# Twelve products with two attention steps ahead, in place of six with one, beside the sparse attention

**Trace summary.** How to read it: one execution, slowest core, us unless ns; L and a number is a source line. 1 busy time by engine, 2 the same in 40 slices (tenths; PEclk the granted TensorE clock), 3 DMA queues, 4 the chain that set the end, 5 groups by cost and what they waited for, 6 DMA issues and landing times.

```text
span 1068.6 us, 14209 instructions
## 1 busy us (share of the span) xinstructions
PE 1053.1 (99%) x5440; PEld 834.3 (78%) x5440; DVE 492.6 (46%) x1035; ACT 456.1 (43%) x785; POOL 399.2 (37%) x300
## 2 busy tenths in 40 slices
PE   8999999999999999999999999999999999999997
PEld 6777776867678876788777888888888888888886
DVE  4754798675671515998588235230000000032434
ACT  6455657676663424323366423342222122233532
POOL 3644530001023342545100154533544444465671
PEclk9999999999999999999999999999999999999999
DMA  8632221111123232233221223223232232323231
GB/s 285 194 98 80 79 74 46 40 41 41 40 74 122 53 99 79 79 102 96 79 79 40 79 79 112 86 79 118 79 114 83 91 105 86 110 79 99 84 113 79
DMA packets 83667, 96.09 MB, mean 90 GB/s; under 512 B 8089, under 2 KB 68722, under 8 KB 83610
## 3 DMA queue, kind: packets, MB, share of 16 engines
q1 hardware_dynamic: 83050, 93.20, 27.7%
q0 software_dynamic: 560, 2.12, 0.6%
HBM read 93.20 MB, written 2.12 MB: 89 GB/s over the span
## 4 chain that ended last, share of the span: by engine, by line
PE 90%; DVE 5%; ACT 2%; SPq 1%; issue 1%; DMA 0%; POOL 0%; DVEq 0%; ACTq 0%
PE bank L1731 54%; PE bank L2022 22%; PE bank L1776 4%; PE bank L1807 3%; PE bank L1848 3%; DVE L L1395 1%; PE bank L1824 1%; PE bank L2003 1%; PE bank L1881 1%; DVE L L1445 1%; SPq L945 1%; PE bank L1958 1%; ACT L L1187 0%; PE bank L1758 0%; DVE w_lo L1613 0%
## 5 line engine op out<-in xcount | busy, mean ns | idle before, releaser
L1012 POOL TENSOR_TENSOR w_lo<-raw,w_hi 128x512 fp32r<-128x512 f32 (+1 forms) x190 | 267.1, 1436 | 442.8 <-ACT w_hi L1072 430.2
L1731 PE MATMUL bank<-h_hi,w_hi 128*128 128x512 f32 (+1 forms) x584 | 235.0, 402 | 2.1 <-DVE h_lo L1655 1.6
L1731 PE MATMUL bank<-h_hi,w_lo 128*128 128x512 f32 (+1 forms) x584 | 228.3, 391 | 0.0
L1731 PE MATMUL bank<-h_lo,w_hi 128*128 128x512 f32 (+1 forms) x584 | 228.0, 390 | 0.0
L1072 ACT ACTIVATE w_hi<-raw 128x512 fp32r<-128x512 f32 (+3 forms) x94 | 112.1, 1222 | 120.5 <-PE bank L1731 116.9
L1050 POOL TENSOR_TENSOR w_lo<-raw,w_hi 128x512 fp32r<-128x512 f32 x88 | 110.7, 1290 | 133.9 <-ACT w_hi L1281 67.0
L2022 PE MATMUL bank<-h_hi,w_hi 128*128 128x512 f32 x352 | 137.2, 390 | 0.9 <-DVE h_lo L1655 0.9
L1731 PEld LDWEIGHTS bank<-h_hi,w_hi 128*128 128x128 f32 (+1 forms) x584 | 109.3, 187 | 35.7 <-issue 8.5
L2022 PE MATMUL bank<-h_hi,w_lo 128*128 128x512 f32 x352 | 137.1, 390 | 0.0
L2022 PE MATMUL bank<-h_lo,w_hi 128*128 128x512 f32 x352 | 137.1, 390 | 0.0
L1731 PE MATMUL bank<-w_hi,h_hi 128*128 128x512 f32 x336 | 131.1, 390 | 0.0
(11 more groups left out here) (192 smaller groups left out, 1220.8 us busy)
## 6 DMA issues: line engine op xcount, KB each, us to landing
raw<-in_w_in SPq DMA_DIRECT2D x30, 1024.0 KB, 5.3
raw<-in_w_ffn_gate SPq DMA_DIRECT2D x11, 1024.0 KB, 5.3
raw<-in_w_ffn_up SPq DMA_DIRECT2D x11, 1024.0 KB, 5.4
raw<-in_w_out SPq DMA_DIRECT2D x8, 1024.0 KB, 5.0
raw<-in_w_ffn_down SPq DMA_DIRECT2D x8, 1024.0 KB, 5.0
pool<-in_cmp_w SPq DMA_DIRECT2D x4, 1024.0 KB, 9.3
raw<-in_w_in SPq DMA_DIRECT2D x6, 512.0 KB, 5.5
raw<-in_w_ffn_down SPq DMA_DIRECT2D x4, 768.0 KB, 4.5
```

Of the source, the lines that this page charges most:

```text
L1012: nc.gpsimd.tensor_tensor(w_lo[:, u.n % 2, cols], raw[:, u.n % 2, cols], w_hi[:, u.n % 2, cols].bitcast(F32), ALU.subtract).then_inc(lo_do ...
L1731: ins = mm(bank[t.bank][0:t.m, :], stationary, moving, start=s and p == 0, stop=e and p == 2, skip_group_check=u.token)
```

**Starting point.**

| what | value |
|---|---|
| median of 3 runs | 1070.03 us (1069.95 to 1070.61) |
| the profiled execution's own time | 1070.45 us |
| its span | 1068.6 us |
| TensorE matmul busy | 1053.1 us (99%) |
| VectorE busy | 492.6 us (46%) |
| ScalarE busy | 456.1 us (43%) |
| granted TensorE clock, mean | 0.999 |

**Task.**

```python
proj = h @ w_in[layer]
dq, dk, dv, dz, nq, nkv, nz, ng = jnp.split(proj, IN_SPLITS, axis=-1)
o_diff = diff_attention(dq, dk, dv, lam, diff_slopes)
o_diff = rms_norm(o_diff, diff_subln_g[layer]) * (1.0 - lam_init) * jax.nn.silu(dz)
o_cmp, p_cmp = compressed_attention(nq, kc, vc)
o_slc = selected_attention(nq, k_slc, nkv[3], sel_idx, nsa_slopes)
o_win = window_attention(nq, k_win, nkv[5], nsa_slopes)
o_nsa = (g[0] * o_cmp + g[1] * o_slc + g[2] * o_win) * jax.nn.silu(nz)
x = x + jnp.concatenate([o_diff, o_nsa], axis=-1) @ w_out[layer]
...
p = jax.nn.softmax(s, axis=-1)      # in each of the attentions
```

**Modification.** The three units (`nz_u[1:] + z_u`) are projected with `size` 4, so in 12 pieces of twelve products where there were 24 of six. Ahead of pieces 1 to 4 stands one step each, as before; ahead of each of pieces 5 to 12 stand two. Both plans have placed 20 steps when the projection ends. The norm of the other attention's output is spread over piece numbers, which are halved with it. In the unchanged `split_ahead`, `size` 4 picks other delays for the splitting of the next unit's weights: with pieces of twelve the high parts come after 0, 0, 1, 1 and the low parts after 1, 2, 3, 3 pieces, where with pieces of six they came after 0, 1, 2, 3 and 2, 3, 4, 5.

```diff
         emit("diff_norm", m=0)
         for m in range(1, 6):
-            later(2 * m, lambda m=m: emit("diff_norm", m=m))
-
-    project(nz_u[1:] + z_u, RING2, 2, ahead("nsa", 24, 4))
+            later(m, lambda m=m: emit("diff_norm", m=m))
+
+    pairs_of_steps = [0]
+
+    def two_ahead():
+
+        pairs_of_steps[0] += 1
+        n = pairs_of_steps[0]
+        attend("nsa", max(2 * n - 4, min(n, 4)) - step_at["nsa"])
+
+    project(nz_u[1:] + z_u, RING2, 4, two_ahead)
     flush()
```

**Outcome.** The edit hardly moved the run time (+0.32%).

| | before | after |
|---|---|---|
| median | 1069.75 us (1069.7 to 1070.61, 7 runs) | 1073.36 us (1072.96 to 1073.87, 7 runs) |
| ratio to before, 95% interval | | 1.0032 [1.0023, 1.0042] |
| profiled execution's own time, its span | 1070.45, 1068.6 us | 1073.22, 1071.4 us |

The kernel became slower by 3.6 us, inside the stated range (1069.0 to 1074.6) and 1.8 us above the predicted 1071.6.

What follows compares the result with a forecast made beforehand. The prediction took TensorE to set the time beside the sparse attention. Waits of 3.1 us, less 0.4 for joined pieces and 1.1 back at the end, gave 1.6 us more: 1071.6 us, range 1069.0 to 1074.6.

Steps and rivals of the forecast that it cites:

- the gain from joined pieces is small (0.4 us): Projection beside sparse attention: twelve products in one piece save 0.03 to 0.05 us for each of eight pairs, about 0.4 us.
- four pairs wait about 0.6 us each on a transposition: Pairs of jobs 6, 8, 10, 18: second step's scores wait 0.6 us each for late second-half logits, 2.4 us together.
- VectorE's backlog costs three more pairs 0.7 us together: Pairs of jobs 4, 14, 16: only VectorE's backlog can hold the second step's scores; 0.7 us allowed together.
- the pair of compressed jobs is free, as it has no scores: Pair of compressed jobs beside the projection: it has no scores, so no wait was counted for it.
- a wait costs only itself: Pairs beside the projection: waits were summed to 3.1 us, with no separate term for overlap lost behind a wait.
- 1.1 us come back at the end of the projection: End of projection: twelve products behind the last step hide ScalarE's exponentials, which delayed emptying the bank; 1.1 us back.
- The likeliest class of the forecast, within 0.2%: Whole kernel: time within 0.2% of before, chance 0.50; faster by over 0.2% had 0.12, slower by over 0.2% 0.38.

**Why the time came out so, and where the prediction held.**

**The main cause.** A step of the attention multiplies scores, multiplies values and transposes probabilities on TensorE; VectorE turns the scores into logits, ScalarE copies the transpositions out, and the next step needs both. Putting two steps side by side takes away the six products during which VectorE and ScalarE handed over what the second step needs, so TensorE waits: 3.55 us more in six of the eight pairs. With the pairs alone and pieces of six kept, the kernel took 1073.5 us, like the changed one (1073.36); with one step at a time again, but the change's schedule of pieces and weight splits kept, it took 1070.13, like the one before (1069.75 to 1070.21).

**That the gain from joined pieces is small (0.4 us): held.** Twelve products take 2.75 to 2.77 us where two times six take 2.78 to 2.80, 0.3 us over eight pairs. The kernel with the pairs alone differs from the changed one by 0.01 us beside the projection, and the one with single steps in the change's schedule from the one before by 0.02, so nothing more of the schedule came to count.

**That four pairs wait about 0.6 us each on a transposition: held.** The logits are kept in a ring of seven half jobs, and in the pairs that begin with jobs 6, 8, 10 and 18 the second half has to wait for a slot that a transposition of the same step empties. These pairs waited 0.56, 0.56, 0.63 and 0.56 us. With a ring of eight half jobs 2.31 us came back beside the projection. That closes: the four waits of 2.31 us and four times 0.07 us of lost overlap (told below) go, and a wait of 0.21 us with its own 0.07 appears in the pair of job 8.

**That VectorE's backlog costs three more pairs 0.7 us together: mis-sized and misplaced.** With the ring of seven one pair, that of jobs 4 and 5, waited, for 0.41 us; those of jobs 14 and 16 did not wait. The 0.21 us that the ring of eight leaves in the pair of job 8 had been covered by the ring's wait.

**That the pair of compressed jobs is free, as it has no scores: this step failed.** Without scores the second step begins with its values at once, and these need ScalarE's copies of the transpositions just made. ScalarE was idle ahead of them for 1.01 us, so this is bare time of a hand-over: transpositions from 257.81, copies from 258.44 for 1.09 us, values at 259.67 where TensorE was free at 258.83, a wait of 0.83 us. With the ring of eight, and with six products put between the two steps of this pair alone, the values did not wait, and the stretch became 0.85 us shorter; the medians, 0.25 us apart against the kernel before, are too wide to show it. The prediction looked for waits on scores alone.

**That a wait costs only itself: a small term left out.** When nothing waits, a group of matmuls starts about 0.07 us before the one ahead has ended, by their rows in order of time. Behind a wait this overlap is gone: the chain gives the scores at 231.55 us 1.14 us, where they take 1.07 without a wait, and the values at 259.67 us 1.09 in place of 1.02. Six times 0.07 are 0.4 us.

**That 1.1 us come back at the end of the projection: this step was mis-sized; 0.38 us came.** ScalarE did begin to empty the last bank 0.20 us after the first transposition behind the projection (291.86 to 292.06), where before it took 1.31 (288.70 to 290.01). But the 1.1 us were ScalarE's. TensorE had other work behind the projection, and in the kernel before it waited only 0.50 us for the scores that hang on this bank:

```profile
293.34 1.14 PE L1776 MATMUL bank<-pool 64*128 64x256 f32 x8 [0.50 <-DVE st L1445]
```

With the lost overlap of 0.07 that is all there was to gain. With rings of eight half jobs in both kernels it came back in full: 0.58 us behind the projection (23.26 to 22.68). With the ring of seven 0.2 us of it was lost again. VectorE, now ahead, ran into the ring: the second half of its next logits waited 0.63 us for a transposition, where before it came so late that it found the slot free. The second half in the kernel before, and in the kernel after:

```profile
292.50 0.69 DVE L1445 CUSTOM_DVE_ANT_0 L<-bank,pool 128x512 f32<-128x512 f32 x1
```

```profile
295.27 0.69 DVE L1453 CUSTOM_DVE_ANT_0 L<-bank,pool 128x512 f32<-128x512 f32 x1 [0.63 <-PE bank L1815]
```

**The sum.** Waits 2.7 + 0.8, lost overlap 0.4, joined pieces -0.3, end -0.4: 3.2 us by these rounded terms, 3.33 by the two traces, 3.6 by the medians. The forecast was 3.1 - 0.4 - 1.1 = 1.6. Its direction and its largest term were right. Of the 3.33 us of the traces 1.7 are missing in it: the compressed pair (0.8), the lost overlap (0.4), the end (0.7) and the gain from joined pieces (0.1), less the backlog (0.3) and the ring's waits (0.1) that were put too high. That the measured time still fell inside the range owes something to its width: 1.2 us of the cost, the compressed pair and the lost overlap, stood in no term. The likeliest class of the forecast, within 0.2%, missed: the kernel is 0.32% slower.

What stays open: that the waits of 0.41 and 0.21 us come of the evacuation ahead of the logits is read from the trace; no run took it away.

**What to carry to other kernels.**

Where one engine is the bound and others feed it, work between two dependent steps is not overhead but cover: before joining steps, write down for every operand of the second one which engine hands it over and how long that takes, values and copies as well as scores. A gain from fewer switches has to be priced from the trace first; here it was 0.04 us a pair against waits of 0.4 to 0.8 us. A gain on an engine that is not the bound is worth at most the wait that the bound engine has there: here 0.5 us and not 1.1. A buffer ring that is one slot short shows as an idle time of the feeding engine that the bound engine ends. As long as other work covers it, it costs nothing: a larger ring brought the kernel before only 0.01 us beside the projection, but 0.53 us behind it, where no products stand between the steps.

**What the runs showed of the hardware.**

- A hand-over from TensorE to ScalarE and back took 1.86 us for two copies of 128x512: 0.63 us from the start of eight transpositions to the first copy, 1.09 for the copies, 0.14 until TensorE began. The transpositions take the first 1.02 us of it, so the first copy begins before the last transposition ends.
- In the chain of the kernel after, 0.14 us passed each time from VectorE's last logits result to TensorE's scores.
- The switch from the projection's products to the attention's matmuls and back cost about 0.04 us net (0.3 us over eight pairs), with a mean granted clock of 0.999.
